# The pool's differences on GpSimd instead of VectorE, with the last pool tiles, one split and one load moved

### Which function is being tuned?

```python
h = rms_norm(x, norm_w)
q, k, v, g_a, u_p, g_p = jnp.split(h @ w_in, [A, 2*A, 3*A, 4*A, 4*A + P], axis=-1)      # A = P = 1024
attn = diff_attention(q, k, v, q_norm_w, k_norm_w, lq1, lk1, lq2, lk2, subln_w, lam)     # 8 heads, two softmaxes each
diffs = [centred_mean(ug[:, :, g], w) - ug[:, :, g] for g, w in enumerate((2, 4, 8, 16))]  # ug: u_p in four groups
pool = jnp.einsum('bsgc,gcd->bsgd', diffs, w_pool) * pool_scale
x = x + concat([attn * silu(g_a), pool * silu(g_p)]) @ w_out
```

### Which lines change?

The differences of the pool are formed by GpSimd, begun once all of x is split and squared and `halo_rstd` is there. The fused multiply and subtract of VectorE becomes two instructions, so that a set has 19 instead of 15, and every one is waited for before the next. In the tile order U 12 to 15 stand behind G 0 to 2, and the turning of the finished pool product is a K tile later. VectorE splits K tile 6 ahead of the rotation of the first keys. The first piece of the first K tile is issued by SyncE behind x's first column block instead of by ScalarE. The last half of the output is added and stored in two parts.

```diff
--- before.py
+++ after.py
@@ -39,8 +39,9 @@
 
 def tile_order():
 
-    own = [("Q", k) for k in range(KT)] + [("P", k) for k in range(KT)] + [("U", k) for k in range(KT)]
-    own += [("G", k) for k in range(7)] + [("W", 0), ("W", 1)] + [("G", k) for k in range(7, KT)]
+    own = [("Q", k) for k in range(KT)] + [("P", k) for k in range(KT)] + [("U", k) for k in range(12)]
+    own += [("G", k) for k in range(3)] + [("U", k) for k in range(12, KT)] + [("G", k) for k in range(3, 7)]
+    own += [("W", 0), ("W", 1)] + [("G", k) for k in range(7, KT)]
     pool_out = [("O", s, half) for half in range(2) for s in range(H)]
     between = [0, 0, 0, 2] + [5] * 5 + [4] * 2 + [5] * 4 + [4]
     order = []
@@ -229,7 +230,8 @@
         lam_summed, lam_exped = sem("lam_summed"), sem("lam_exped")
         act_step, dve_step = sem("act_step"), sem("dve_step")
         eps_set, ident_scaled = sem("eps_set"), sem("ident_scaled")
-        halo_mean, halo_exped = sem("halo_mean"), sem("halo_exped")
+        halo_mean, halo_exped, halo_scaled = sem("halo_mean"), sem("halo_exped"), sem("halo_scaled")
+        pool_step = sem("pool_step")
         own_copied, turned, gate_copied = sem("own_copied"), sem("turned"), sem("gate_copied")
         q_squared, q_summed, q_mean, q_rstd = sem("q_squared"), sem("q_summed"), sem("q_mean"), sem("q_rstd")
         q_ready, q_hi_done, q_lo_done = sem("q_ready"), sem("q_hi_done"), sem("q_lo_done")
@@ -298,6 +300,52 @@
                 nc.gpsimd.tensor_scalar(own_h[:, k, :], xt_raw[:, k % XT_SLOTS, 0:OWN], nw[:, k:k + 1], None, ALU.mult
                                         ).then_inc(own_h_ready, 1)
 
+            tt = nc.gpsimd.tensor_tensor
+            steps = [0]
+
+            def chain(ins):
+                steps[0] += 1
+                ins.then_inc(pool_step, 1)
+                pool.wait_ge(pool_step, steps[0])
+
+            def pool_rows(c):
+
+                ks = slice(c * D_STEPS, (c + 1) * D_STEPS)
+                slots = slice(c % 3 * D_STEPS, (c % 3 + 1) * D_STEPS)
+                hi, lo = xt_hi[:, ks].bitcast(F32), xt_lo[:, ks].bitcast(F32)
+                chain(tt(row_x[:, :, 0:HALO], hi[:, :, SEQ - HALO:SEQ], lo[:, :, SEQ - HALO:SEQ], ALU.add))
+                chain(tt(row_x[:, :, HALO:HROWS], hi[:, :, 0:OWN + HALO], lo[:, :, 0:OWN + HALO], ALU.add))
+                chain(tt(row_x[:, :, :], row_x[:, :, :], halo_rstd[:, :].unsqueeze(1).to_broadcast([P, D_STEPS, HROWS]),
+                         ALU.mult))
+                own = slice(HALO, HALO + OWN)
+                if c == 3:
+                    pool.wait_ge(w_used, AT["U", D_STEPS - 1] + 1)
+                chain(tt(row_a[:, :, 1:HROWS], row_x[:, :, 0:HROWS - 1], row_x[:, :, 1:HROWS], ALU.add))
+                chain(tt(row_b[:, :, 2:HROWS - 1], row_a[:, :, 1:HROWS - 2], row_a[:, :, 3:HROWS], ALU.add))
+
+                def mean(gr, rows):
+                    ends = rows[:, :, own].rearrange("p k (e j) -> p k e j", j=HALO)[:, :, 0:OWN // HALO:OWN // HALO - 1]
+                    chain(tt(ends, ends, edge[:, gr].unsqueeze(1).to_broadcast([P, D_STEPS, 2, HALO]), ALU.mult))
+                    chain(nc.gpsimd.tensor_scalar(rows[:, :, own], rows[:, :, own], 1.0 / WINDOWS[gr], None, ALU.mult))
+                    return tt(d_whole[:, slots, gr, :], rows[:, :, own], row_x[:, :, own], ALU.subtract)
+
+                chain(mean(0, row_a))
+                chain(tt(row_a[:, :, 4:HROWS - 3], row_b[:, :, 2:HROWS - 5], row_b[:, :, 6:HROWS - 1], ALU.add))
+                chain(mean(1, row_b))
+                chain(tt(row_b[:, :, own], row_a[:, :, HALO - 4:HALO + OWN - 4], row_a[:, :, HALO + 4:HALO + OWN + 4],
+                         ALU.add))
+                chain(mean(2, row_a))
+                chain(mean(3, row_b))
+                pool.sem_inc(d_ready, 1)
+
+            pool.wait_ge(xt_hi_ready, KT)
+            pool.wait_ge(xt_lo_ready, KT)
+            pool.wait_ge(x_squared, KT)
+            pool.wait_ge(consts_in, 16)
+            pool.wait_ge(halo_scaled, 1)
+            for c in range(KT // D_STEPS):
+                pool_rows(c)
+
         @block.sync
         def _(sp):
             def load_tile(n):
@@ -325,9 +373,8 @@
 
             for k in range(K_STEPS):
                 load_xt(k)
-                if k:
-                    cols = slice(k * KCOLS, (k + 1) * KCOLS)
-                    sp.dma_start(raw[:, 0, cols], t["w_first"][k]).then_inc(piece_in[k], 16)
+                cols = slice(k * KCOLS, (k + 1) * KCOLS)
+                sp.dma_start(raw[:, 0, cols], t["w_first"][k]).then_inc(piece_in[k], 16)
             load_tile(at(1))
             for k in range(K_STEPS, KT):
                 load_xt(k)
@@ -357,10 +404,14 @@
                 if n == V_AT[8]:
                     sp.wait_ge(k_lo_ready, ROUNDS)
                     sp.dma_start(x_own[:, :], t["x_own"]).then_inc(x_own_in, 16)
-            for half in range(2):
-                sp.wait_ge(out_ready, half + 1)
-                sp.dma_start(t["out"][:, half * NB:(half + 1) * NB], out_sb[:, half, :]).then_inc(stored, 16)
-            sp.wait_ge(stored, 16 * 2)
+            sp.wait_ge(out_ready, 1)
+            sp.dma_start(t["out"][:, 0:NB], out_sb[:, 0, :]).then_inc(stored, 16)
+            for part in range(2):
+                sp.wait_ge(out_ready, part + 2)
+                cols = slice(part * KCOLS, (part + 1) * KCOLS)
+                sp.dma_start(t["out"][:, NB + part * KCOLS:NB + (part + 1) * KCOLS], out_sb[:, 1, cols]
+                             ).then_inc(stored, 16)
+            sp.wait_ge(stored, 16 * 3)
 
         @block.tensor
         def _(pe):
@@ -595,7 +646,7 @@
                 if n == at(13):
                     attend(4)
                     attend(5)
-                if n == at(13, 5):
+                if n == at(14, 5):
                     turn_diff()
                 if n == at(15, 4):
                     key_sum(6)
@@ -646,7 +697,6 @@
         @block.scalar
         def _(act):
             act.dma_start(vecs[:, :], t["vecs"]).then_inc(vecs_in, 16)
-            act.dma_start(raw[:, 0, 0:KCOLS], t["w_first"][0]).then_inc(piece_in[0], 16)
             nc.scalar.preload_act_table_set(LN_EXP)
             steps = [0]
 
@@ -973,37 +1023,7 @@
                 chain(tt(halo_step[:, :], halo_step[:, :], halo_ms[:, :], ALU.mult))
                 chain(ts(halo_step[:, :], halo_step[:, :], -0.5, 1.5, ALU.mult, ALU.add))
                 chain(tt(halo_step[:, :], halo_step[:, :], halo_rs[:, :], ALU.mult))
-                chain(tt(halo_rstd[:, :], halo_step[:, :], inside, ALU.mult))
-
-            def pool_rows(c):
...
-                    return stt(out=d_whole[:, slots, gr, :], in0=rows[:, :, own], scalar=1.0 / WINDOWS[gr],
-                               in1=row_x[:, :, own], op0=ALU.mult, op1=ALU.subtract)
-
...
-                mean(2, row_a)
-                chain(mean(3, row_b))
-                dve.sem_inc(d_ready, 1)
+                tt(halo_rstd[:, :], halo_step[:, :], inside, ALU.mult).then_inc(halo_scaled, 1)
 
             def newton(root, mean, square, to):
 
@@ -1145,11 +1165,16 @@
                     dve.wait_ge(w_used, V_AT[k - Z_SLOTS] + 1)
                 ts(z_st[:, k % Z_SLOTS], turned_bank(Z_BANK[k % 2]), nw[:, k:k + 1], None, ALU.mult).then_inc(z_ready, 1)
 
-            def finish(half):
-                dve.wait_ge(w_used, AT["A", H - 1, half] + 1)
+            def finish_first():
+                dve.wait_ge(w_used, AT["A", H - 1, 0] + 1)
                 dve.wait_ge(x_own_in, 16)
-                tt(out_sb[:, half, :], ps[:, OUT_BANK[half], :], x_own[:, half * NB:(half + 1) * NB], ALU.add
-                   ).then_inc(out_ready, 1)
+                tt(out_sb[:, 0, :], ps[:, OUT_BANK[0], :], x_own[:, 0:NB], ALU.add).then_inc(out_ready, 1)
+
+            def finish_last(part):
+                dve.wait_ge(w_used, STEPS)
+                cols = slice(part * KCOLS, (part + 1) * KCOLS)
+                tt(out_sb[:, 1, cols], ps[:, OUT_BANK[1], cols], x_own[:, NB + part * KCOLS:NB + (part + 1) * KCOLS],
+                   ALU.add).then_inc(out_ready, 1)
 
             dve.wait_ge(vecs_in, 16)
             chain(nc.vector.memset(small[:, :], 1.0))
@@ -1179,15 +1204,13 @@
             halo_rows()
             tables()
             k_root(0)
+            split_lo(6)
             k_cos(0)
             k_sin()
             k_rotated()
-            split_lo(6)
             k_low(0)
             lam_sign()
             split_lo(7)
-            pool_rows(0)
-            pool_rows(1)
             split_lo(8)
             k_copy(1)
             k_partner()
@@ -1221,13 +1244,11 @@
             at_scale(3)
             at_low(2)
             at_low(3)
-            pool_rows(2)
             scale_gate()
             split_lo(12)
             k_copy(2)
             k_partner()
             split_lo(13)
-            pool_rows(3)
             k_cos(2)
             k_sin()
             k_rotated()
@@ -1268,8 +1289,9 @@
```

(5 more changed lines are left out.)

### What does the profiler show before the change?

How to read it: one execution, slowest core, us unless ns; L and a number is a source line. 1 busy time by engine, 2 the same in 40 slices (tenths; PEclk the granted TensorE clock), 3 DMA queues, 4 the chain that set the end, 5 groups by cost and what they waited for, 6 DMA issues and landing times.

```text
span 296.8 us, 3851 instructions; the slowest of 8 cores (290.0 to 296.8 us)
## 1 busy us (share of the span) xinstructions
PE 278.5 (94%) x1468; PEld 179.5 (60%) x1468; DVE 170.3 (57%) x282; ACT 90.9 (31%) x138; POOL 17.5 (6%) x23
## 2 busy tenths in 40 slices
PE   1999999979999999999779999999899999999995
PEld 0767574544745758767557646335577788787231
DVE  1499775999799696869894003794343333321100
ACT  3697812220251723450513102412721111100200
POOL 4197000000000000000000000000000000000000
PEclk9999999989999999999995999999999999999999
DMA  7999999839999979659970996999999999999700
GB/s 150 313 300 292 315 322 293 324 96 276 316 345 337 256 203 299 202 171 268 321 265 19 258 273 197 269 302 337 333 340 335 319 321 331 332 334 338 254 36 35
DMA packets 23633, 78.88 MB, mean 266 GB/s; under 512 B 2752, under 2 KB 3392, under 8 KB 23616
## 3 DMA queue, kind: packets, MB, share of 16 engines
q1 hardware_dynamic: 23328, 78.50, 85.2%
q10 hardware_dynamic: 288, 0.15, 0.2%
HBM read 78.11 MB, written 0.52 MB: 265 GB/s over the span
## 4 chain that ended last, share of the span: by engine, by line
PE 64%; DVE 17%; DMA 10%; issue 4%; ACT 4%; SPq 1%; DVEq 0%; ACTq 0%
PE ps L368 64%; DMA e_raw<-in_w_tiles 7%; DMA raw<-in_w_tiles 3%; DVE w_lo L893 2%; DVE sq L1066 1%; DVE g L1067 1%; DVE sq L1065 1%; ACT w_hi L663 1%; DVE probs L1092 1%; DVE x_acc L912 1%; DVE kn L1074 1%; DVE rot L1077 1%; DVE kn L1080 1%; DVE small L1095 1%; DVE sq L1056 1%
## 5 line engine op out<-in xcount | busy, mean ns | idle before, releaser
L368 PE MATMUL ps<-xt_hi,w_hi 128*128 128x512 f32 x128 | 43.1, 419 | 5.9 <-ACT w_hi L669 5.8
L368 PE MATMUL ps<-xt_hi,w_lo 128*128 128x512 f32 x128 | 41.4, 406 | 2.1 <-DVE w_lo L893 2.1
L368 PE MATMUL ps<-raw,own_h 128*64 128x512 f32 x184 | 42.2, 598 | 0.0
L368 PE MATMUL ps<-xt_lo,w_hi 128*128 128x512 f32 x128 | 41.3, 405 | 0.6 <-DVE xt_lo L904 0.6
L368 PEld LDWEIGHTS ps<-xt_hi,w_hi 128*128 128x128 f32 x128 | 24.6, 198 | 15.1 <-ACT w_hi L669 6.1
L1146 DVE TENSOR_SCALAR z_st<-ps,vecs 128x512 f32<-128x512 f32 x16 | 12.0, 751 | 37.7 <-PE ps L368 37.7
L368 PEld LDWEIGHTS ps<-xt_hi,w_lo 128*128 128x128 f32 x128 | 24.9, 196 | 8.3 <-DVE w_lo L893 2.9
L368 PEld LDWEIGHTS ps<-xt_lo,w_hi 128*128 128x128 f32 x128 | 24.7, 194 | 7.1 <-DVE xt_lo L904 1.8
L368 PE MATMUL ps<-at_hi,xs_hi 128*128 128x512 f32 x64 | 26.0, 406 | 0.0
L368 PEld LDWEIGHTS ps<-raw,own_h 128*64 128x64 f32 x184 | 12.2, 136 | 22.7 <-issue 22.2
L368 PE MATMUL ps<-at_lo,xs_hi 128*128 128x512 f32 x64 | 25.3, 396 | 0.0
(11 more groups left out here) (155 smaller groups left out, 346.3 us busy)
## 6 DMA issues: line engine op xcount, KB each, us to landing
raw<-in_w_tiles SPq DMA_DIRECT2D x97, 512.0 KB, 9.7
e_raw<-in_w_tiles SPq DMA_DIRECT2D x32, 512.0 KB, 18.9
xt_raw<-in_x_cols SPq DMA_DIRECT2D x16, 256.0 KB, 7.0
xs_raw<-in_x_slices SPq DMA_DIRECT2D x8, 512.0 KB, 19.2
consts<-in_consts SPq DMA_DIRECT2D x1, 512.0 KB, 13.1
x_own<-in_x_own SPq DMA_DIRECT2D x1, 512.0 KB, 20.2
out<-out_sb SPq DMA_DIRECT2D x2, 256.0 KB, 2.0
raw<-in_w_first SPq DMA_DIRECT2D x3, 128.0 KB, 6.8
```

The source lines that it names most:

```text
L368: return nc.tensor.matmul(dst, lhs, rhs, start=start, stop=stop, skip_group_check=True)
```

### How fast was the old version?

| | |
|---|---|
| time before, median of 2 runs | 313.65 us (312.64 to 314.66) |
| the profiled execution's own time | 298.59 us |
| its span, slowest core (7) of 290.0 to 296.8 | 296.8 us |
| TensorE busy (PE) | 278.5 us, 94% |
| VectorE busy (DVE) | 170.3 us, 57% |
| ScalarE busy (ACT) | 90.9 us, 31% |
| GpSimd busy (POOL) | 17.5 us, 6%, last instruction begins at 31.26 us |
| halo_rstd, which the differences need, written | 52.75 us |
| first matmul of a pool tile (`raw`, `d_whole`) | 119.69 us |
| chain that ended last | PE 64%, DVE 17%, DMA 10% |
| granted clock, mean of core 1 (span 290.0) and core 7 | 1.000 and 0.982 |
| DMA, whole span | 78.88 MB, mean 266 GB/s |

### What happened to the run time?

The kernel now needs 2.1% less time.

The change makes the kernel faster: 290.8 us (median of the 11 executions that count, 289.7 to 293.1), a ratio of 0.9786 to the kernel before, 95% interval 0.9742 to 0.9831. Against 290.8 / 0.9786 = 297.1 us that is 6.4 us, between 5.0 and 7.7; that it is faster is clear, whether by more than 2% the interval leaves open. Executions in which one die ran at a lower granted clock throughout (313.65 us before was the median of two such) are left out of this ratio; in the experiments, on other chips, one die was like that in nearly every execution, so there the cores of the other die are compared.

A forecast was written before the change was run, and what follows sets the result against it. TensorE, busy 278.5 of 296.8 us, was taken as the bound, stopping only for late VectorE handovers. Stops 5.8, clock perhaps 1, last sum about 0.3, less front up to 0.5: about 6.5 us, so 307.2 us, between 300.5 and 313.5.

The forecast's parts named there:

- All three stops go: 5.8 us: TensorE's waits for VectorE at the seventh keys tile's low half (2.1), rotated keys' low half (1.6), softmax rows (2.1 us) vanish.
- The two engines hinder each other: Smaller rival: GpSimd and VectorE contend on SBUF, VectorE gives back half the gain; result within 2% (chance of that band 0.42).
- The clock's dip goes in part, 1 us: TensorE's granted-clock dip in slice 22, after the stops near 146 and 154 us, partly goes: perhaps 1 us gained.
- The front costs 0.5 us, the halved last sum gives 0.3: One more issue in front on SyncE's queue costs up to 0.5 us; the halved last sum gives back about 0.3 us.
- GpSimd's sets are in time: Four difference sets, 18 us each from 53 us, ready before pool tiles starting at 119.7 us, last set needed near 158.
- the end at 126 us: When GpSimd would finish the fourth difference set, at 962 ns for each of 19 instructions a set.

### Why was the prediction right?

The main cause of the gain: VectorE, relieved of the pool's differences and with the seventh split moved ahead, no longer hands over late to TensorE. Stops of 2.1, 1.6 and 2.1 us (5.8 in all) became 0.2, 0.9 and 0.6 us (1.7), and the granted clock's drops behind them went too. At full clock the net gain is that of the two late stops: on a core without any drop the first pool tile began no earlier than before (118.06 and 117.99 us), the last output tiles 3.6 us earlier. With the differences put back on VectorE and all else kept, the stops of 1.6 and 2.1 us came back, and on one chip, on its less throttled die, that kernel took 293.5 us where the full change took 290.1 and the kernel before 294.9.

- *"All three stops go: 5.8 us."* All three went, but 1.5 us came back at 95 and 108 us, each a wait for VectorE. The net was 4.1 us: the term was sized 1.7 us too high. A removed wait uncovers the next one: with the differences back on VectorE the wait at 95 us was even 1.3 us. And VectorE was slower than in the rows before: it lost 22.4 us of work and only 12.2 us of busy time, because its 128x1024 instructions rose from 1.23 to as much as 1.80 us while GpSimd worked.
- *"The two engines hinder each other" as a rival.* It happened, by 10.2 us on VectorE, but not at the price of half the gain: TensorE's two new waits for VectorE are 1.5 us in all, and the one at 95 us is there without GpSimd too. The page "GPSIMD Engine Reference" of the Trainium skill, section 8 (Key points), says that GpSimd shares its SBUF interfaces with VectorE, with contention when a VectorE instruction has two SBUF inputs. The trace agrees: the 128x1024 instructions that were slowed have two (19 of 28 such were), while VectorE's copy of the keys from PSUM held its 1.22 us in both kernels.
- *"The clock's dip goes in part, 1 us."* Too small. In the kernel before, seven cores dropped to half clock at the end of the stop near 61 us and five behind those near 146 and 154 us; in the changed kernel none of eight did. By the clock record all drops that went were worth 3.0 us per core on average, by TensorE's busy time 2.4. The term priced the dip near 156 us alone (worth 1.7 us on average) and left out the one behind the first stop (1.5 us), which the clock row of the kernel before shows as well. That the drops hang on the stops is borne out by runs: with the split put back behind the rotation the stop grew to between 3.9 and 4.9 us and all eight cores fell to half clock in it or behind it; on the same chip, with the split early, none did at that place. But not each stop brings a drop: core 1 had all three stops in the kernel before and no drop. The page "TensorE: Matmul & The Clock Gate" of the Trainium skill, Part 1, has the array at 1.2 GHz when idle and 2.4 GHz when busy; the traces agree, with 0.5 behind stops and 1.0 else. That page also tells, further on in Part 1, of a peak-current limiter that takes a whole die to 13/16 and holds it there while the load lasts. The two other chips, on which the further kernels ran, agree in the level, 0.81 and on one die above all; but there it came and went within each execution, in pieces of 1.5 to 25 us.
- *"The front costs 0.5 us, the halved last sum gives 0.3."* On core 1 the front cost 0.3 us; on the mean of the eight cores the first waits add up to 5.6 us in both kernels. The end gave nothing: from the last matmul to the end of the span it is 3.2 us on all cores before, and 3.2 to 3.7 us after. The two part sums take 0.76 us in all for 0.69 of the whole one, and a second store is issued behind the first. This term had the wrong sign or was nil.
- *"GpSimd's sets are in time."* They were, though the end at 126 us was wrong by 22 us. The price of an instruction was near the 962 ns that was assumed (76 instructions, 73 us), but the fourth set stood 12.7 us for its slots, a wait that the prediction's sum does not have, and was ready at 147.8, some 8 us before its first tile at 156.05. In the old tile order it came 2.4 to 3.5 us late. An undisturbed sum of 256 elements took GpSimd 0.73 us against 0.43 on VectorE, 1.7 times as long; a whole set, with four more instructions and the hindrance, took 18.6 to 22.5 us against 5.8, over three times as long.

The sum was given as 6.5 us (its terms add up to 6.6) and 6.4 were measured, with 5.0 to 7.7 open. The 307.2 us were counted from 313.65 us and the 290.8 belong to 297.1 us, so the ratios are what compares: 0.979 forecast, 0.979 measured. The mechanism was right, but so close a number is luck, by errors that cancel: the stops were put 1.7 us too high and the end 0.3 us or more too hopeful, the clock 1.4 to 2 us too low. What the prediction did not see is that the move alone would lose. With only the differences moved to GpSimd the kernel took 309.1 us beside 303.0: the stop at 61 us grew to 4.5 us, since the norm and rotation steps of the first keys stood ahead of the split, and they and the split, slowed by GpSimd, took 10.9 us in place of 8.6, and a stop of 2.7 us arose before the thirteenth pool tile. Without the early split the change was 2.3 us slower than before on the less throttled die, without the later tiles it could not be told from the kernel before (0.3 us faster, between 0.9 faster and 0.3 slower).

Two things stay open. What the clock gives on another chip is not shown: on the less throttled die of the third chip the gain was 4.8 us (4.0 to 5.7) at equal granted clock, little more than the 4.1 us of the stops, so the 2.4 to 3.0 us of the clock rest on one profiled execution of each kernel on the first chip. And why one core drops behind a 2.1 us stop and another does not, no run here shows.

### What carries over to other kernels?

Work moved to an idle engine is not free for the engine it leaves: count what both slow down, here 10 us given back of 22, and put what others wait for ahead of the stretch in which they overlap. A short stop of TensorE can cost more than its length, when the clock drops behind it; look at the granted clock by slice next to the waits. And when several small moves come together, take each one away in turn: the part that looked like the gain lost 6 us alone.

### What was not expected of the hardware?

- Past the first 30 us: behind a stop of 2.1 us seven of eight cores ran TensorE at half clock for 3.4 us, and the eighth, with the same stop, kept its clock. In or behind stops of 2.4 us and more all eight fell, in the three kernels that had such; behind a stop of 1.5 us or less that stood alone none did.
- The same GpSimd multiply over 64 elements took 0.32 or 1.19 us, and one VectorE multiply over 1024 took 1.23 or 1.78 us, by what the other engine was doing.
- On a die granted 0.81 for half of the time, 3.7 us of stops for VectorE, seen on the other die of the same execution, were 0.3 us on core 0 of the slowed one: a slowed TensorE hides the lateness of the others. Whether it hides the worth of the change as well is not shown: on that die the change still took 4.2 us less (2.9 to 5.8), at a slightly higher clock.
